# mLSTM output rows kept over used queries, and their head normalisation spread over other stages

## The diff under test

`finish_mlstm` and its stage are gone. The prompt's hidden rows are written over the used queries in `qkT`, those of the samples to a part of `hTf`. Squares, mean and root of the sample rows move into the samples' mLSTM stage, the reciprocal and the product of gate and gain into `prep_stage` (after VectorE's copies), the 20 scalings of head rows into `prompt_attention`. The spread of the sample queries (`qm`) is built in the prompt's mLSTM stage. The sixth call of `comp.hidden` moves from the end of the samples' stage to the start of `prompt_attention`.

```diff
-        hh = ropf[:, 0:TT * 512].rearrange("p (t w) -> p t w", t=TT)
+        def hidden_rows(t, h):
+            return qkT[:, h, t * P:t * P + P] if t < TP else hTf[:, 3072 + MD * h:3072 + MD * h + MD]
+        spread_q = ropf[:, 0:1024].rearrange("p (h b t) -> p h b t", h=MH, b=DB)
...
         def prompt_mlstm(l, comp):
...
+                        if (h, t) == (2, 0):
+                            link(nc.vector.memset(spread_q, 0.0))
+                            for b in range(DB):
+                                link(nc.vector.tensor_copy(spread_q[:, :, b, 4 * b:4 * b + 4],
+                                                           qkT[:, 0:MH, SEQ + 4 * b:SEQ + 4 * b + 4]))
...
-                dve.wait_ge(gated, 1)
-                o = z[:, :, ZO:ZO + 512].rearrange("p t (h d) -> p t h d", h=MH)
-                hn_gain = pr("hn").rearrange("p (a b w) -> p a b w", a=1, b=1).to_broadcast([P, TT, MH, MD])
-                link(nc.vector.tensor_tensor(o, o, hn_gain, ALU.mult))
...
         def sample_mlstm(l, comp):
...
             def _(pe):
                 pe.wait_ge(n_ld, 16)
-                pe.wait_ge(dv, 1)
...
             def _(act):
...
+                def square(h):
+                    act.wait_ge(rows_in, h + 1)
+                    if h:
+                        act.wait_ge(squared_in, h)
+                    square_head(TP, h).then_inc(squared_in, 1)
                 for h in range(MH):
...
+                    if h:
+                        square(h - 1)
...
+                square(MH - 1)
+                act.wait_ge(means, 1)
+                nc.scalar.activation(stat[:, 100:120], stat[:, 100:120], ACT.Sqrt)
                 store(MH - 1)
-                comp.hidden(act, 5)
...
             def _(dve):
...
-                link(nc.vector.memset(qm, 0.0))
-                for b in range(DB):
-                    ins = nc.vector.tensor_copy(qm[:, :, b, 4 * b:4 * b + 4], qkT[:, 0:MH, SEQ + 4 * b:SEQ + 4 * b + 4])
-                    link(ins) if b < DB - 1 else ins.then_inc(dv, 1)
...
+                    if h == MH - 1:
+                        dve.wait_ge(squared_in, MH)
+                        nc.vector.tensor_scalar(stat[:, 100:120], stat[:, 100:120], 1.0 / MD, EPS, ALU.mult,
+                                                ALU.add).then_inc(means, 1)
...
-        def finish_mlstm(l, comp):
...
-                for h in range(MH):
-                    ins = square_head(TP, h)
...
-                nc.scalar.activation(stat[:, 20:40], stat[:, 0:20], ACT.Sqrt).then_inc(root, 1)
...
-                nc.vector.tensor_scalar(stat[:, 0:20], stat[:, 100:120], 1.0 / MD, EPS, ALU.mult, ALU.add).then_inc(go, 1)
-                dve.wait_ge(root, 1)
-                link(nc.vector.reciprocal(stat[:, 40:60], stat[:, 20:40]))
-                for t in range(TT):
-                    for h in range(MH):
-                        o = z[:, t, ZO + MD * h:ZO + MD * h + MD]
-                        nc.vector.scalar_tensor_tensor(
-                            out=o, in0=hh[:, t, MD * h:MD * h + MD], scalar=stat[:, 40 + MH * t + h:41 + MH * t + h],
-                            in1=o, op0=ALU.mult, op1=ALU.mult)
...
         def prep_stage(l):
...
                     nc.vector.tensor_copy(o, i).then_inc(ed, 1)
+                link(nc.vector.reciprocal(stat[:, 100:120], stat[:, 100:120]))
+                o = z[:, :, ZO:ZO + 512].rearrange("p t (h d) -> p t h d", h=MH)
+                hn_gain = pr("hn").rearrange("p (a b w) -> p a b w", a=1, b=1).to_broadcast([P, TT, MH, MD])
+                link(nc.vector.tensor_tensor(o, o, hn_gain, ALU.mult))
...
         def prompt_attention(l, comp):
...
+                comp.hidden(act, DB - 3)
                 for u in (DB - 2, DB - 1):
...
+                def head_rows(first, last):
+                    for t, h in [(t, h) for t in range(TT) for h in range(MH)][first:last]:
+                        o = z[:, t, ZO + MD * h:ZO + MD * h + MD]
+                        nc.vector.scalar_tensor_tensor(out=o, in0=hidden_rows(t, h),
+                                                       scalar=stat[:, 100 + MH * t + h:101 + MH * t + h], in1=o,
+                                                       op0=ALU.mult, op1=ALU.mult)
+                head_rows(0, 13)
                 comp.add_pairs(dve, DB - 2)
                 comp.take_odd(dve, link, DB - 2)
                 comp.evict(dve, DB - 3)
+                head_rows(13, MH * TT)
                 comp.finish_even(dve, DB - 2)
...
             sample_mlstm(l, comp)
-            finish_mlstm(l, comp)
             prep_stage(l)
```

More of the change, by code:

```diff
@@ L1071, in build @@
         KSC = float(MD) ** -0.5
-        hh = ropf[:, 0:TT * 512].rearrange("p (t w) -> p t w", t=TT)
+        def hidden_rows(t, h):
+            return qkT[:, h, t * P:t * P + P] if t < TP else hTf[:, 3072 + MD * h:3072 + MD * h + MD]
+        spread_q = ropf[:, 0:1024].rearrange("p (h b t) -> p h b t", h=MH, b=DB)
         hsq = lambda t, h: stat[:, 100 + MH * t + h:101 + MH * t + h]
         def square_head(t, h):
-            return nc.scalar.activation(gain[:, 640:640 + MD], hh[:, t, MD * h:MD * h + MD], ACT.Square, accum_out=hsq(t, h))
+            return nc.scalar.activation(gain[:, 640:640 + MD], hidden_rows(t, h), ACT.Square, accum_out=hsq(t, h))
         def prompt_mlstm(l, comp):
@@ L1081, in prompt_mlstm @@
                  "hidden", "state_copied")]
-            gated = sem("mlp_gates_ready")
             PB_AT = (0, 512, 896, 1152)
@@ L1182, in _ @@
                     if h == 0:
-                        nc.scalar.activation(z[:, :, ZO:ZI], z[:, :, ZO:ZI], ACT.Sigmoid).then_inc(gated, 1)
+                        nc.scalar.activation(z[:, :, ZO:ZI], z[:, :, ZO:ZI], ACT.Sigmoid)
                 act.wait_ge(cc_ok, MH)
@@ L1241, in _ @@
                         link(nc.vector.reciprocal(stat[:, 1:2], stat[:, 0:1]))
-                        nc.vector.tensor_scalar(hh[:, t, MD * h:MD * h + MD], o[:, 0:128], stat[:, 1:2], None,
+                        nc.vector.tensor_scalar(hidden_rows(t, h), o[:, 0:128], stat[:, 1:2], None,
                                                 ALU.mult).then_inc(h_ok, 1)
@@ L1268, in sample_mlstm @@
             kw, pT, tmp, decB, qm = (ropf[0:NS, 2592:2720], ropf[0:NS, 2720:2752], ropf[0:NS, 2752:2881],
-                                     ropf[:, 2884:2916].rearrange("p (h b) -> p h b", h=MH),
-                                     hTf[:, 0:1024].rearrange("p (h b t) -> p h b t", h=MH, b=DB))
+                                     ropf[:, 2884:2916].rearrange("p (h b) -> p h b", h=MH), spread_q)
+            rows_in, squared_in, means = [sem(f"mls_{n}") for n in ("rows", "squares", "head_means")]
             vm = hTf[0:NS, 1024:2048].rearrange("p (b d) -> p b d", b=DB)
@@ L1300, in _ @@
                     comp.products(pe)
-                    pe.wait_ge(dv, 3 * h + 2)
+                    pe.wait_ge(dv, 3 * h + 1)
                     nc.tensor.matmul(chunk, pT, vh, start=True, stop=True).then_inc(ia, 1)
                     comp.products(pe)
-                    pe.wait_ge(dv, 3 * h + 3)
+                    pe.wait_ge(dv, 3 * h + 2)
                     for q in range(2):
@@ L1362, in _ @@
                     if h == 0:
-                        link(nc.vector.memset(hh[:, TP, :], 0.0))
-                    link(nc.vector.tensor_scalar(hh[0:NS, TP, MD * h:MD * h + MD], tmp[:, 0:128], stat[0:NS, 1:2], None,
-                                                 ALU.mult))
+                        link(nc.vector.memset(hTf[:, 3072:3584], 0.0))
+                    nc.vector.tensor_scalar(hidden_rows(TP, h)[0:NS], tmp[:, 0:128], stat[0:NS, 1:2], None,
+                                            ALU.mult).then_inc(rows_in, 1)
                     if h == 0:
@@ L1386, in _ @@
                     nc.vector.tensor_copy(stat[0:1, 2:3], stat[0:1, 1:2]).then_inc(dv, 1)
-                    dve.wait_ge(dv, 3 * h + 4)
+                    dve.wait_ge(dv, 3 * h + 3)
                     nc.vector.tensor_copy(stat[0:1, 3:4], stat[0:1, 2:3]).then_inc(cs_st, 1)
                 comp.finish_even(dve, 5)
-        def finish_mlstm(l, comp):
[L1393 to L1398, removed]
-                for h in range(MH):
-                    ins = square_head(TP, h)
-                    link(ins) if h < MH - 1 else ins.then_inc(last, 1)
-                act.wait_ge(go, 1)
-                nc.scalar.activation(stat[:, 20:40], stat[:, 0:20], ACT.Sqrt).then_inc(root, 1)
[L1405 to L1408, removed]
-                nc.vector.tensor_scalar(stat[:, 0:20], stat[:, 100:120], 1.0 / MD, EPS, ALU.mult, ALU.add).then_inc(go, 1)
-                dve.wait_ge(root, 1)
-                link(nc.vector.reciprocal(stat[:, 40:60], stat[:, 20:40]))
-                for t in range(TT):
-                    for h in range(MH):
-                        o = z[:, t, ZO + MD * h:ZO + MD * h + MD]
-                        nc.vector.scalar_tensor_tensor(
```

(6 more changed lines are left out.)

## The program it belongs to

```python
def mlstm_chunk(state, inp):
    ...
    h = num / jnp.maximum(jnp.abs(den), jnp.exp(-m_t))[..., None]
    ...

def mlstm_output(h, z_o, hn_g):
    B, NH, T, DV = h.shape
    h = rms_norm(h.transpose(0, 2, 1, 3), hn_g).reshape(B, T, NH * DV)
    return (h * jax.nn.sigmoid(z_o.astype(jnp.float32))).astype(z_o.dtype)

def compress(x, pos_emb, w1, w2):
    ...
    return jax.nn.silu(flat @ w1) @ w2
```

## The kernel as it stood

| | |
|---|---|
| time, median of 3 runs | 2382.4 us (2373.74 to 2383.13) |
| profiled execution, own time | 2392.09 us |
| its span | 2390.6 us |
| TensorE matmul busy | 2174.9 us (91%) |
| VectorE busy | 1257.4 us (53%) |
| ScalarE busy | 553.0 us (23%) |
| mean granted TensorE clock | 0.936 of full |

### One profiled run, no edit

The page is one execution under the profiler, slowest core; times in us unless marked ns, Lnnn a source line. Parts: engine busy times, 40 slices in busy tenths (PEclk is TensorE's granted clock), DMA queues, the critical chain, the costliest instruction groups (busy, mean ns, idle before and its releaser), DMA issues. The chain is left out here.

```text
span 2390.6 us, 33639 instructions
## 1 busy us (share of the span) xinstructions
PE 2174.9 (91%) x11172; PEld 1541.1 (64%) x11172; DVE 1257.4 (53%) x2807; ACT 553.0 (23%) x1326; POOL 209.1 (9%) x405
## 2 busy tenths in 40 slices
PE   7999986878988999999989998868879889999998
PEld 5644765555454888888866447655554548888887
DVE  3554664556256555536434556645562565455454
ACT  2221313444024111100012214134531231110001
POOL 2332000221000000000023310003200000000000
PEclk9999988788898999999989999887889889999999
DMA  7545335254221121221255443342551211122122
GB/s 287 155 122 173 92 111 172 68 169 175 116 91 71 66 76 71 100 92 71 74 204 154 121 161 106 119 150 74 169 219 68 88 71 71 71 106 86 71 77 94
DMA packets 82370, 276.95 MB, mean 116 GB/s; under 512 B 14249, under 2 KB 40426, under 8 KB 67122
## 3 DMA queue, kind: packets, MB, share of 16 engines
q1 hardware_dynamic: 55826, 198.71, 23.9%
q0 software_dynamic: 14592, 58.75, 7.8%
q10 hardware_dynamic: 11808, 17.56, 2.1%
HBM read 260.28 MB, written 56.57 MB: 133 GB/s over the span
## 5 line engine op out<-in xcount | busy, mean ns | idle before, releaser
L410 PE MATMUL ps<-ring,hT 128*128 128x512 f32 (+5 forms) x1152 | 372.2, 552 | 12.6 <-ACT hT L551 6.9
L410 PEld LDWEIGHTS ps<-ring,hT 128*128 128x128 f32 (+1 forms) x1152 | 177.3, 175 | 193.9 <-issue 171.2
L2464 PE MATMUL ps<-hT,ring 128*128 128x272 f32 x1024 | 245.4, 398 | 1.8 <-DVEq L254 1.8
L2464 PEld LDWEIGHTS ps<-hT,ring 128*128 128x128 f32 x1024 | 197.7, 193 | 43.5 <-issue 1.3
L849 PE MATMUL ps<-ring 128*128 128x256 f32 (+2 forms) x768 | 204.3, 416 | 4.4 <-ACTq L254 2.5
L297 POOL DMA_DIRECT2D staged_pages<-in_cx x256 | 124.9, 488 | 924.3 <-issue 924.3
L849 PEld LDWEIGHTS ps<-ring 128*128 128x128 f32 x768 | 150.8, 203 | 40.5 <-issue 10.1
L2610 PE MATMUL ps<-ring,arena 128*128 128x256 f32 x640 | 148.3, 380 | 2.2 <-DVEq L254 2.2
L2610 PEld LDWEIGHTS ps<-ring,arena 128*128 128x128 f32 x640 | 121.5, 190 | 20.8 <-issue 4.6
L2464 PE MATMUL ps<-arena,ring 128*128 128x272 f32 x512 | 122.7, 393 | 3.5 <-DVE arena L2525 3.5
L280 POOL DMA_DIRECT2D ring<-in_kx x128 | 68.7, 536 | 565.5 <-issue 548.5
(11 more groups left out here) (433 smaller groups left out, 3217.9 us busy)
## 6 DMA issues: line engine op xcount, KB each, us to landing
ring<-in_wst SPq DMA_DIRECT2D x52, 2048.0 KB, 8.5
staged_pages<-in_cx POOLq DMA_DIRECT2D x256, 128.0 KB, 2.3
ring<-in_kx SPq DMA_DIRECT2D x128, 64.0 KB, 1.9
ring<-in_kx POOLq DMA_DIRECT2D x128, 64.0 KB, 2.1
ring<-in_mkv SPq DMA_DIRECT2D x4, 2048.0 KB, 8.2
out_win_s<-in_win SPq DMA_DIRECT2D x16, 508.0 KB, 10.1
ring<-in_ahead SPq DMA_DIRECT2D x3, 2048.0 KB, 7.5
ring<-in_cT SPq DMA_DIRECT2D x8, 512.0 KB, 3.6
```

What stands on the lines that cost most here:

```text
L410: ins = nc.tensor.matmul(bank[rows, 0:n], a, b, start=(m < groups), stop=(m >= len(mms) - groups))
L2464: ins = nc.tensor.matmul(bank(s, m), w[:, k, :], b[:, k, :], start=(k == 0), stop=(k == 3))
```

## Measured

New time over old: 0.9935, so faster.

| | before | after |
|---|---|---|
| time, median of 4 runs | 2382.77 us (2373.74 to 2385.37) | 2365.0 us (2363.75 to 2365.97) |
| span of the profiled execution | 2390.6 us | 2364.0 us |
| mean granted TensorE clock | 0.936 | 0.947 |

The ratio of the times is 0.9935, with a 95% interval of 0.9912 to 0.9958: the kernel became 0.4 to 0.9% faster, and the medians lie 17.8 us apart. The two profiled executions lie 26.6 us apart; the four timed runs of the kernel before spread over 11.6 us, and its profiled execution, at 2392.09 us, was above all of them, so differences between the two traces come out larger than those between the medians.

The account below looks back on a forecast made before the run. TensorE was taken to bound the kernel; -10.8 - 3.3 + 2.0 + 2.4 + 0.5 = -9.2 us a layer, about -18 us for two layers, gave 2364 us, 8 times in 10 between 2352 and 2375.

Parts of the forecast that it names:

- The predicted gain of 10.8 us a layer from the removed stage: Between samples' stage and prep: transposes start near 372.8 instead of 383.56 us, 10.8 us less a layer.
- The predicted 3.3 us a layer from the earlier start of the samples' stage: Samples' stage start: TensorE waits only for hidden rows, until 314.48 instead of 318.19 us, about 3.3 us less.
- The predicted 2 us for the spread in the prompt's stage: Prompt's mLSTM stage: of the moved query spread, at most 3.2 us, 2 us a layer is exposed and given back.
- The predicted 2.4 us for the product of gate and gain behind prep's copies: End of prep: the 2.82 us product follows the last copy, so prep ends about 2.4 us later.
- The predicted nothing for the 20 head scalings: Attention: thirteen scalings fill 3.5 us of VectorE's 5.07 us wait, the others the next wait; cost nothing.
- The 0.5 us estimated for a lower clock in the first products: Compressed prompt attention: the longer gap before its first products may lower the granted clock, costing 0.5 us a layer.
- The feared wait for pages: Products wait for pages arriving no earlier; gain lost, spread's 3.2 us left over, 2389 us; any slower result given 0.03.
- The sum: All gains and costs over one layer together: -9.2 us, about -18 us for two layers.
- The strong rival to the main cause: Posed with the experiments: samples' earlier start, with shorter low-clock stretch behind it, carries near half the gain; no chance given.

## Looking back

### Why the prediction was right

**The main cause.** The kernel is faster because TensorE no longer waits for a stage whose result it does not need. In each layer it stood idle for 13.85 us between the samples' mLSTM and the transposes of prep, while ScalarE squared and VectorE scaled head rows; now it stands 3.1 to 3.2 us. With that stage removed and the two other moves undone (the spread of the sample queries and the product of gate and gain back in their old places), the kernel took 2368.0 us against 2384.9: 16.9 us less, where the whole change gave 17.8 against the runs of its own comparison and 19.9 against these. With that stage put back, and the two other moves kept, it took 2385.0 us, the time of the kernel before.

**The predicted gain of 10.8 us a layer from the removed stage** was right: 10.7 and 10.8 us less standing in the two layers. The prediction put all of it down to the finishing stage, but it counted from ScalarE's last store at 372.6 us, and behind that store ScalarE still ran the sixth call of the compression's `hidden` until 374.31, which the change moves to the attention. So by the trace about 1.7 us are that call's and about 9 the stage's; no run moved the one without the other.

**The predicted 3.3 us a layer from the earlier start of the samples' stage** was right for the stand: 3.65 us in both layers. What it left out is what follows the stand. From the samples' first matmul to prep's first transpose, with the 10.7 us of the finishing stage taken off where it is present, TensorE takes 54.5 to 54.7 us behind a stand of 6.67 us (four layers of two kernels), but 50.0 to 53.3 us behind one of 3.03 us (six layers of three kernels). The low clock (0.5) lasted until 10 us after the samples' first matmul in both layers before; after the change it ended 4.5 us after it in layer 1 and did not show in layer 2. That is about 3 us a layer that the sum did not have. The Trainium skill, "TensorE: Matmul & The Clock Gate", Part 1, puts it as "the default state is throttled, and activity releases the throttle"; the trace agrees in the direction: before, the clock was at 0.5 behind the stand and back at 1.00 only after TensorE had worked again for those 10 us.

**The predicted 2 us for the spread in the prompt's stage** was right for the work itself: 2.2 us at the same clock, of which TensorE waits 1.89 in the open. In three of the six layers that have the spread there, one of them layer 2 of the changed kernel, the clock was low right behind this wait, which made the stage another 1.6 us longer (eight products took 3.02 us instead of 1.89). Whether the wait brings that about was not tried.

**The predicted 2.4 us for the product of gate and gain behind prep's copies** was right: the stand before the first 32 products of the compressed attention grew from 1.01 and 1.52 us to 3.43.

**The predicted nothing for the 20 head scalings** was right: thirteen take 3.50 us beside TensorE's first products, and VectorE still waits 3.30 us for TensorE after them.

**The 0.5 us estimated for a lower clock in the first products** was the mis-sized term: the 32 products took 10.70 and 10.31 us instead of 8.03, so 2.7 and 2.3 us. The prediction named no row behind the 0.5. Its reason, the longer stand before them, explains a part. With the finishing stage present and a stand of 3.12 us the products took 9.69 and 10.48 us, against 8.03 behind 1.01 and 1.52 us in the kernel before. With the stage gone and the product moved ahead of prep's copies the stand was 1.52 us, and they took 9.59 and 9.72 us, against 10.70 and 10.31 behind 3.43. But the rest comes without a longer stand: with the stage gone and both other moves undone they took 9.44 and 9.51 us behind 1.52. What differs from the kernel before there is what lies earlier. In the kernel before, the 13.85 us stand already ended at the low level, which lasted into prep's transposes (in layer 1 it came back there once more and ended about 1 us before the products), and the first products ran at 1.00 throughout. Without that stand the low level falls later, partly on the dense products. That this order of events is the cause was not tried by itself and stays open. Each kernel has one trace, and two layers of one kernel behind the same stand differ by up to 0.8 us, so chance may have a share.

**The feared wait for pages**, by which the kernel would have taken 2389 us, did not come: after the change TensorE waits for VectorE's stage end before the products, and the second 32 products follow with no stand.

**The sum** was -9.2 us a layer. The traces show -12.7 and -11.0 us over these stages, the medians -8.9 a layer; the traced execution of the kernel before was 9.3 us above its median. The two clock terms, about -3 and +2.5 us, were missing or too small, and being of opposite sign they largely cancelled. That the sum came nearer than its parts is luck. The strong rival to the main cause, that the earlier start with its better clock carries half of the gain, is refuted by the times of the two halves, as ratios to the kernel before: 1.0004 with the stage back, 0.9924 with the stage gone and the two other moves undone. The traces have the changed kernel 3.2 us a layer shorter over these stages than the one with the two other moves undone; the intervals of the times are too wide to confirm that.

### What to carry to other kernels

Look for the stage that the critical engine only waits out: if the next stage does not read its result, what it costs is its whole length and one meeting of the engines, and its work can be put into waits that its engines have anyway, once its operands have a place to stay. When work is moved into another stage, look where in that stage its engine waits, not only whether it does: the same 2.83 us product cost nearly 2 us of standing behind the copies, and no such stand when run ahead of them. And when a stand grows shorter or longer, look at the granted clock of the matmuls behind it, in both directions: here that was worth about 3 us won in one place and 2.5 us lost in another.

### What the runs showed of the hardware

The granted clock stood at one of two levels, 0.5 or 1.0 of full (1.2 or 2.4 GHz), or within a stretch at a mixture of them. Eight products of 128x256 took 3.78 us at the low level in the kernel before (in both layers, behind stands of 6.67 and 6.69 us) and 1.99 us at the high one in the kernel after. With an idle stretch of 10.7 us removed, the low level did not vanish but also stood where it had not been: at 0.51 from 378 to 384 us, over the first products. Behind a stand of 1.52 us the same 32 products took 8.03 us in one kernel and 9.4 to 9.7 us in two others, and behind one of 3.12 us they took 9.69 us in one layer and 10.48 in the other. So the length of the last stand alone does not tell at which level the next matmuls run.
